# Decoder layer with attention, pooling and expert retrieval: the second norm's output moved from SBUF into PSUM, and the attention scores sent through two banks in turn

## The chip, the cores and the metric

One core of a Trainium2 chip runs the whole kernel. The metric is the device time of one execution in microseconds; of the kernel before there are three runs, with a median of 3578.2 us (3576.3 to 3584.08). A run's profile shows five engines: PE (matmul), DVE (vector), ACT (scalar), POOL (GpSimd) and SP, whose queue issues plain loads and stores. PEld is PE's weight load.

## What is computed

One layer of a decoder for 1040 prompt positions (16 of them learned) and 32 new tokens of 8 sample sequences. All in float32:

```python
h = rmsnorm(x, norm1_g)
q, k, v, p = split(h @ w_in)                       # q, k normed and rotated
s = einsum(q, k) * 64 ** -0.5                      # 4 heads, 2 components each
a = softmax(s[:, 0]) - lam * softmax(s[:, 1])      # causal
x = x + concat([rmsnorm(a @ v) * c, pool_mix(p)]) @ w_out
h2 = rmsnorm(x, norm2_g)
sc = (h2 @ w_query) . sub_keys                     # 8 heads, 2 x 128 keys
eidx, gate = top16 of the 16 x 16 best sums, softmax
act = gelu(einsum('td,thkd->thk', h2, w_u[eidx])) * gate
x = x + einsum('thk,thkd->td', act, w_v[eidx])
```

Each token picks 8 x 16 = 128 of 16384 experts; each expert is one row of 1024 floats in w_u and one in w_v.

## The kernel before

The tokens make up 9 tiles of 128 rows (the last has 48). A head section computes q, k, v and the pooling for all tiles, and folds w_query and sub_keys into one matrix. Then a main loop runs over tiles t and picks k = 0 to 127, and in each step does two things side by side: the expert work of tile t (g_step) and a slice of the attention and routing of tile t + 1 (a_part).

*The expert work of a pick.* POOL gathers one row per token of w_u (gather_u, L549) and one of w_v (gather_v, L556) into a ring of five slots, always in the order u(k+1), v(k); a gather moves 128 rows of 4 KB. DVE multiplies the u row with h2 and adds up (g_step, L1453, one custom instruction over 128x1024), ACT makes gelu, times gate, and a diagonal matrix (L997 to L1018), PE multiplies the diagonal with the v row and adds into Y (L833). u_free and v_free give the slot's halves back to POOL: the first after the gelu, the second after PE's matmuls. The last tile's 128 picks are folded into 64 steps. h2 of the tile at work stands in SBUF, in h2c; it is made once per tile in promote (L1442) from x1n, r2 and g2w.

*The order.* Each engine has its own in-order program, and a class Plan says at which step k an engine does which piece of a_part: `head0 + headw * h + offset` for head h, with offsets for scores (PE), scale (DVE), exp (ACT), combine (DVE), flip (PE), evac (ACT) and values (PE). After the heads come att, squares, norm, the projection (one step per matmul), x1, its flips, the routing (32 steps), take (ACT copies a quarter of the routing scores), top_part (DVE, the choosing of the 16 best: 40 units over `tops` steps), gate, and promote_lo, which copies the first half of the next tile's row numbers to where POOL reads them and releases idx_lo. POOL waits for idx_lo at pick 0 of a tile. The softmax of the gates ends two steps after gate and releases a_over, on which SP's queue loads the mask and q of the tile after (L452, L453). Before: att at step 44, top from 77, gate at 121, promote_lo at 122.

At the end of a tile (turn) DVE waits for the last v row to land, copies the second half of the row numbers (L1439), makes h2 (L1442), does the first dot, and copies Y out (finish).

*The heads.* PSUM has eight banks: Y two, S0 two, S1 two, T and O one each. Component 0 of the scores goes to S0, component 1 to S1; PE writes both in four steps (scores_of, L657), DVE scales each, adds the mask and takes the minimum (scale_mask, L1169), ACT takes exp in place (L912), DVE combines the two, PE flips the result through T (L685), ACT copies it back (L924), and PE multiplies with V (L698). In the last tile 48 more keys are scored into T (L665). The routing's four quarters use S0 and S1.

Of the kernel before, what the change touches and what calls it, by code (L numbers as in the profile page):

```python
# [32 lines left out]
P = 128  # L33
# [60 lines left out]
class Plan:  # L94
# [31 lines left out]
def plan_of(t):  # L126
    first = Plan(head0=0, headw=4, scores=(0, 0, 0, 0), scale=(0, 0), exp=(0, 0), combine=(2, 2), flip=(2, 2, 2),
                 evac=(2, 2, 2), values=(3, 3, 3, 3), tops=40)
    second = Plan(head0=33, headw=3, scores=(0, 0, 0, 0), scale=(1, 1), exp=(1, 1), combine=(2, 2), flip=(3, 3, 3),
                  evac=(3, 3, 3), values=(4, 4, 4, 4), tops=43)  # L130
    return first if t == 0 else second if t == 1 else Plan()
# [23 lines left out]
def build(nc, x, xT, g1T, w_in, gqk, cs, mt, mst, state, w_pool, b_poolT, scaleT, wqT, skT, g2T, g2b, lams,  # L155
          rows01, w_out, subT, mask, mext, msam, ktc, vc, pages, wu, wv, iota,
          y_all, k_all, v_all, p_last, state_old):
    with ExitStack() as ctx:
# [116 lines left out]
        S = [S0, S1]  # L275
# [5 lines left out]
        route_bank = [S0[:, 0:512], S0[:, 512:1024], S1[:, 0:512], S1[:, 512:1024]]  # L281
# [64 lines left out]
        route_ready, sc_ready = sem("route_ready"), sem("sc_ready")  # L346
        gexp_in, gexp_out = sem("gexp_in"), sem("gexp_out")
# [221 lines left out]
        def _(pe):  # L569
# [76 lines left out]
            def scores_of(h, u, t):  # L646

                c, m = divmod(u, 2)
# [3 lines left out]
                if u == 0:  # L652
                    pe.wait_ge(s_free, n(s_free))
                w = keys_of(t)
                lo, hi = m * 512, min((m + 1) * 512, w)
                if lo < w:
                    mm = pe.matmul(bank_of(c, t)[:, lo:hi], qT[r, h, :], KT3[r, h, lo:hi], start=True, stop=True)  # L657
                    if hi == w and t < LAST:
                        mm.then_inc(s_ready, 1)
                if u == 3 and t == LAST:  # L660

                    pe.wait_ge(t_free, n(t_free))
                    for c in range(2):
# [4 lines left out]
                    pe.sem_inc(s_ready, 2)  # L668
# [112 lines left out]
            def route(u):  # L781
# [5 lines left out]
                mm = pe.matmul(route_bank[q], aT[:, c * P:(c + 1) * P], w_route[:, c, q * 512:(q + 1) * 512],  # L787
# [68 lines left out]
        def _(act):  # L856
# [51 lines left out]
            def exps(c, t):  # L908
# [9 lines left out]
                if c == 1:  # L918
# [10 lines left out]
            def a_part(k, t):  # L929
                at = PLAN[t]  # L930
                for h in range(HEADS):
                    for c in at.head(k, at.exp, h):
                        exps(c, t)
# [44 lines left out]
                for q in range(4):  # L978
                    if k == at.take[q]:
# [3 lines left out]
                        act.activation(work[:, q * 512:(q + 1) * 512], route_bank[q], ACT.Copy, scale=r2)\  # L983
                            .then_inc(act_own, 1)
                        act.wait_ge(act_own, n(act_own))
                        act.sem_inc(sc_ready, 1)  # L986
                        if q == 3:
# [54 lines left out]
        def _(dve):  # L1042
# [116 lines left out]
            def scale_mask(h, c, t):  # L1159

                last = t == LAST
                if c == 0:
                    if h == 0:
                        dve.wait_ge(mask_in, n(mask_in, 16))
                    else:
                        dve.wait_ge(a_used, n(a_used))
# [5 lines left out]
                if last:  # L1172
                    dve.tensor_tensor_reduce(out=[ex0, ex1][c], in0=T[:, c * ROWS8:(c + 1) * ROWS8], in1=emask[:, :],
                                             scale=-(QK ** -0.5), scalar=3e38, op0=ALU.add, op1=ALU.min,
                                             accum_out=nmx[:, 2 + c:3 + c]).then_inc(dve_own, 1)
                    dve.wait_ge(dve_own, n(dve_own, 2))
                    dve.tensor_tensor(nm[:, c:c + 1], nmx[:, c:c + 1], nmx[:, 2 + c:3 + c], ALU.min).then_inc(dve_own, 1)
                dve.wait_ge(dve_own, n(dve_own))
                dve.sem_inc(nm_ready, 1)
                if c == 1:  # L1180
                    dve.sem_inc(s_free, 1)
                    if last:
                        dve.sem_inc(t_free, 1)
# [170 lines left out]
            def a_part(k, t):  # L1354
                at, last = PLAN[t], t == LAST
                for h in range(HEADS):
                    for c in at.head(k, at.scale, h):
                        scale_mask(h, c, t)
# [308 lines left out]
```

## Time and profile before

| | |
|---|---|
| median of 3 runs | 3578.2 us |
| the profiled execution | 3570.07 us |
| its span, first to last instruction | 3568.3 us |
| mean granted clock of TensorE | 0.966 |
| busy PE / DVE / ACT / POOL | 85% / 62% / 40% / 66% |
| bytes read from HBM | 1200.28 MB |

The page divides the span into 40 slices and shows each engine's busy share in tenths. A group of instructions stands under its line of the kernel, its engine, what it writes and reads, the shapes, the count, the busy time and the mean of one in ns, and the idle time of the engine before it with what ended that idle time. "issue" means that the engine waited for nothing that the profile shows. In the timeline each line has the start and the duration in us.

### The profile page before, as it was taken

To read this page: it belongs to the slowest core of one execution; us is meant where nothing else is said; L and a number is where in the kernel's file an instruction comes from. 1 tells how busy PE (TensorE), PEld (TensorE's weight loads), DVE (VectorE), ACT (ScalarE), POOL (GpSimd) and SP (SyncE) were. 2 spreads that over 40 slices of the span, in tenths; PEclk is the share of its full clock that TensorE was granted. 3 is DMA by queue.
4 is the path that set the end of the run, shared out by engine and by line. 5 is a ranking of instruction groups with operands and counts; after the bars stand their busy time and mean duration, and the time that the engine had idled before them with its cause. 6 is when DMAs were issued, how large, how long until landed. Compare 5 with 4: busy or idle time off the path is not lost.

```text
span 3568.3 us, 32021 instructions
## 1 busy us (share of the span) xinstructions
PE 3032.1 (85%) x7602; PEld 1299.3 (36%) x7602; DVE 2194.6 (62%) x5105; ACT 1422.0 (40%) x3904; POOL 2345.8 (66%) x2195
## 2 busy tenths in 40 slices
PE   7999777897898789878987898788978897889777
PEld 3446632332343233333433333243324332344211
DVE  2223277487559655965596549654975497457944
ACT  1121124434543453345334633454346433443333
POOL 0000046777777777777777777777777777567776
PEclk9999799999999999999999999999999999899999
DMA  5224369999999999999999999999999999899999
GB/s 201 83 88 154 124 228 346 354 385 394 406 392 382 397 394 378 380 381 378 377 385 383 370 382 372 381 351 385 382 384 358 383 373 383 278 334 383 379 395 372
DMA packets 342465, 1216.24 MB, mean 341 GB/s; under 512 B 39640, under 2 KB 40024, under 8 KB 342152
## 3 DMA queue, kind: packets, MB, share of 16 engines
q0 software_dynamic: 313344, 1140.99, 83.8%
q1 hardware_dynamic: 27904, 69.11, 5.5%
q10 hardware_dynamic: 1040, 4.19, 0.3%
q8 instruction: 61, 1.00, 0.1%
q14 instruction: 116, 0.95, 0.1%
HBM read 1200.28 MB, written 14.04 MB: 340 GB/s over the span
## 4 chain that ended last, share of the span: by engine, by line
POOL 31%; PE 30%; DVE 16%; issue 12%; ACT 7%; DMA 4%; ACTq 0%; DVEq 0%; SPq 0%; POOLq 0%; PEldq 0%
PE Y L833 13%; POOL big L556 13%; POOL big L549 13%; DVE big L1453 5%; PE Y L589 3%; PE S L589 3%; POOL slot L549 3%; POOL slot L556 3%; ACT L997 2%; DMA slot<-in_wv,idx_c 2%; DVE qpw L1287 2%; PE S L657 2%; PE S L767 2%; DVE qpw L1284 1%; PE S L787 1%
## 5 line engine op out<-in xcount | busy, mean ns | idle before, releaser
L833 PE MATMUL Y<-big,diag 128*128 128x512 f32 (+1 forms) x3540 | 1762.2, 626 | 395.2 <-ACT diag L1018 270.5
L1453 DVE CUSTOM_DVE_ANT_0 big<-big,h2c 128x1024 f32<-128x1024 f32 x885 | 1081.3, 1229 | 570.0 <-DMA big<-in_wu,idx_c 537.7
L549 POOL DMA_INDIRECT big<-in_wu,idx_c x885 | 935.6, 1057 | 549.3 <-issue 264.0
L833 PEld LDWEIGHTS Y<-big,diag 128*128 128x128 f32 (+1 forms) x3540 | 632.6, 191 | 1398.3 <-issue 977.4
L556 POOL DMA_INDIRECT big<-in_wv,idx_c x885 | 952.3, 1076 | 272.4 <-issue 263.8
L997 ACT ACTIVATE gel<-dots 128x1 f32<-128x1 f32 x1088 | 219.1, 201 | 1298.1 <-DVE dots L1453 1249.8
L833 PE MATMUL Y<-slot,diag 128*128 128x512 f32 (+1 forms) x812 | 403.1, 620 | 79.1 <-ACT diag L1018 47.0
L1018 ACT ACTIVATE diag<-ident,amp 128x128 f32<-128x128 f32 x1024 | 411.2, 402 | 34.1
L1014 ACT ACTIVATE amp<-gel,gate_c 128x1 f32<-128x1 f32 x1088 | 320.6, 295 | 130.7 <-ACT gel L997 4.0
L1453 DVE CUSTOM_DVE_ANT_0 slot<-slot,h2c 128x1024 f32<-128x1024 f32 x203 | 249.5, 1229 | 144.3 <-DMA slot<-in_wu,idx_c 137.0
L787 PE MATMUL S<-big,work 128*128 128x512 f32 x576 | 290.8, 595 | 0.9 <-issue 0.9
L549 POOL DMA_INDIRECT slot<-in_wu,idx_c x203 | 222.2, 1095 | 80.6 <-issue 58.6
L556 POOL DMA_INDIRECT slot<-in_wv,idx_c x203 | 216.4, 1066 | 61.9 <-issue 61.6
L833 PEld LDWEIGHTS Y<-slot,diag 128*128 128x128 f32 (+1 forms) x812 | 143.1, 190 | 298.2 <-issue 205.7
L528 POOL TENSOR_TENSOR big<-big 128x1024 f32<-128x1024 f32 x9 | 17.5, 1943 | 244.9 <-DMA big<-in_xT 244.9
L787 PEld LDWEIGHTS S<-big,work 128*128 128x128 f32 x576 | 109.9, 191 | 139.5 <-issue 139.5
L1284 DVE MAX8 qpw<-work 128x8 f32<-128x128 f32 (+1 forms) x432 | 126.6, 327 | 36.6 <-ACTq L986 36.1
L1287 DVE FIND_INDEX8 qpw<-qpw,work 128x8 uint32<-128x128 f32 (+1 forms) x432 | 138.0, 330 | 0.0
L1169 DVE CUSTOM_DVE_ANT_0 work<-S,maskw 128x1024 f32<-128x1024 f32 (+7 forms) x72 | 58.2, 808 | 129.1 <-PE S L657 51.3
L924 ACT ACTIVATE work<-T 128x512 f32<-128x512 f32 (+3 forms) x83 | 44.3, 534 | 195.4 <-PE T L685 157.4
L997 ACT ACT_TABLE_LOAD x88 | 112.9, 1283 | 13.0 <-DVE dots L1453 8.9
L589 PE MATMUL Y<-big 128*128 128x512 f32 x256 | 113.2, 601 | 4.7 <-issue 4.7
(189 smaller groups left out, 2138.0 us busy)
## 6 DMA issues: line engine op xcount, KB each, us to landing
big<-in_wu,idx_c POOLq DMA_INDIRECT x885, 6.3
big<-in_wv,idx_c POOLq DMA_INDIRECT x885, 6.3
big<-in_w_in SPq DMA_DIRECT2D x8, 1024.0 KB, 11.0
big<-in_wqT SPq DMA_DIRECT2D x4, 2048.0 KB, 7.8
big<-in_xT SPq DMA_DIRECT2D x9, 512.0 KB, 3.5
big<-in_x SPq DMA_DIRECT2D x9, 512.0 KB, 4.6
big<-in_mt SPq DMA_DIRECT2D x9, 512.0 KB, 5.3
qp_dram<-big SPq DMA_DIRECT2D x9, 512.0 KB
```

The lines of the kernel that those rows point to most:

```text
L549: pool.indirect_dma_start(ring[s][:, 0:D], None, wu, bass.IndirectOffsetOnAxis(ap=idx_c[:, k:k + 1], axis=0)).then_inc(u_landed[s], 16)
L556: pool.indirect_dma_start(ring[s][:, D:2 * D], None, wv, bass.IndirectOffsetOnAxis(ap=idx_c[:, k:k + 1], axis=0)).then_inc(v_landed[s], 16)
L589: mm = pe.matmul(zbank[q], hxT[par][:, c * P:(c + 1) * P], w_in_sb[:, q, c, :], start=(c == 0), stop=(c == DC - 1))
L657: mm = pe.matmul(bank_of(c, t)[:, lo:hi], qT[r, h, :], KT3[r, h, lo:hi], start=True, stop=True)
L787: mm = pe.matmul(route_bank[q], aT[:, c * P:(c + 1) * P], w_route[:, c, q * 512:(q + 1) * 512], start=(c == 0), stop=(c == DC - 1), skip_g ...
L833: mm = pe.matmul(Y[0:w, m * 512:(m + 1) * 512], diag[:, s * P:s * P + w], ring[s][:, D + m * 512:D + (m + 1) * 512], start=(k == 0), stop= ...
L997: act.activation(gel[:, s:s + 1], dots[:, s:s + 1], ACT.Gelu).then_inc(act_own, 1)
L1014: act.activation(amp[:, s:s + 1], gel[:, s:s + 1], ACT.Copy, scale=gate_c[:, k:k + 1])\
L1018: act.activation(diag[:, s * P:s * P + w], (ident if w == P else fold_id)[:, 0:w], ACT.Copy, scale=amp[:, s:s + 1]).then_inc(diag_ready, 1)
L1284: dve.max(values[:, g, lo:lo + 8], source[:, g, :]).then_inc(dve_own, 1)
L1287: dve.max_index(indices[:, g, lo:lo + 8], values[:, g, lo:lo + 8], source[:, g, :])\
L1453: dot = dve.tensor_tensor_reduce(out=ring[s][:, 0:D], in0=ring[s][:, 0:D], in1=h2c[:, :], scale=1.0, scalar=0.0, op0=ALU.mult, op1=ALU.add ...
```

## The change

h2 moves into the two banks of S1 (named H), and the dot takes it as its first operand. The scores have S0 alone: component 1 first, then component 0, each after the other has been scaled. The scale comes at offsets 3 and 8 (after scores at 0, 1 and at 4, 5), the exps at 4 and 9, the rest of a head three steps later than before; heads still start every nine steps. Everything behind the heads moves by three steps, top_part has 45 steps instead of 44, and so gate comes at 125 and promote_lo at 126. In tile 0 (which carries the attention of tile 1) the heads start every four steps instead of three; there top_part starts at 85 instead of 80, over 40 steps. The attention of the last tile has its extra score matmuls at offset 6 and both exps at 9. The routing uses S0's halves twice, with a new semaphore route_free.

```diff
-    def __init__(self, head0=1, headw=9, scores=(0, 1, 2, 3), scale=(4, 5), exp=(5, 6), combine=(8, 9),
-                 flip=(10, 11, 12), evac=(11, 12, 12), values=(12, 13, 14, 15), tops=44):
+    def __init__(self, head0=1, headw=9, scores=(0, 1, 4, 5), scale=(3, 8), exp=(4, 9), combine=(11, 12),
+                 flip=(13, 14, 15), evac=(14, 15, 15), values=(15, 16, 17, 18), tops=45):
...
+        self.exp_last = (9, 9)
...
-    second = Plan(head0=33, headw=3, scores=(0, 0, 0, 0), scale=(1, 1), exp=(1, 1), combine=(2, 2), flip=(3, 3, 3),
-                  evac=(3, 3, 3), values=(4, 4, 4, 4), tops=43)
+    second = Plan(head0=33, headw=4, scores=(0, 0, 2, 2), scale=(1, 3), exp=(2, 3), combine=(4, 4), flip=(5, 5, 5),
+                  evac=(5, 5, 5), values=(6, 6, 6, 6), tops=40)
+    last = Plan(scores=(0, 1, 4, 6))
...
-        S = [S0, S1]
+        H = S1
...
-        route_bank = [S0[:, 0:512], S0[:, 512:1024], S1[:, 0:512], S1[:, 512:1024]]
+        route_bank = [S0[:, 0:512], S0[:, 512:1024]]
...
-            return S0[:, 512 * c:512 * c + P] if t == 0 else S[c][:, 0:keys_of(t)]
+            return S0[:, 512 * c:512 * c + P] if t == 0 else S0[:, 0:keys_of(t)]
...
             def scores_of(h, u, t):
-                c, m = divmod(u, 2)
+                turn, m = divmod(u, 2)
+                c = 1 - turn
...
-                if u == 0:
+                if m == 0 and (turn == 0 or t > 0):
                     pe.wait_ge(s_free, n(s_free))
...
-                    if hi == w and t < LAST:
+                    if hi == w and (t < LAST or turn == 0):
                         mm.then_inc(s_ready, 1)
...
             def route(u):
...
+                if c == 0 and q >= 2:
+                    pe.wait_ge(route_free, n(route_free))
...
             def exps(c, t):
-                if c == 1:
+                if c == 0:
                     act.sem_inc(exp_ready, 1)
...
             def scale_mask(h, c, t):
-                if c == 0:
-                    if h == 0:
-                        dve.wait_ge(mask_in, n(mask_in, 16))
-                    else:
-                        dve.wait_ge(a_used, n(a_used))
+                if c == 1 and h == 0:
+                    dve.wait_ge(mask_in, n(mask_in, 16))
+                if c == 0 and h > 0:
+                    dve.wait_ge(a_used, n(a_used))
...
-                if c == 1:
+                if c == 0 or t > 0:
                     dve.sem_inc(s_free, 1)
...
             def promote(t, last=False):
-                dve.scalar_tensor_tensor(h2c[:, :], x1n, r2, g2w[:, :], ALU.mult, ALU.mult).then_inc(dve_own, 1)
+                dve.scalar_tensor_tensor(H[:, :], x1n, r2, g2w[:, :], ALU.mult, ALU.mult).then_inc(dve_own, 1)
...
             def g_step(t, k):
-                dot = dve.tensor_tensor_reduce(out=ring[s][:, 0:D], in0=ring[s][:, 0:D], in1=h2c[:, :],
+                dot = dve.tensor_tensor_reduce(out=ring[s][:, 0:D], in0=H[:, :], in1=ring[s][:, 0:D],
```

## Rows read from the trace of the kernel before

**Rows 1.** The slices of the page, 40 in all: busy share of the 16 DMA engines in tenths.

```profile
DMA  5224369999999999999999999999999999899999
```

**Rows 2.** Costliest groups, kept apart by shape: busy us, mean ns | idle before, releasers.

```profile
L1453 DVE CUSTOM_DVE_ANT_0 big<-big,h2c 128x1024 f32<-128x1024 f32 x885 | 1081.3, 1229 | 570.0 <-DMA big<-in_wu,idx_c 537.7 <-DVE sm L1169 5.8 <-DVE work L1390 3.0
...
L549 POOL DMA_INDIRECT big<-in_wu,idx_c x885 | 935.6, 1057 | 549.3 <-issue 264.0 <-DVEq L1480 213.5 <-ACTq L999 71.8
...
L1169 DVE CUSTOM_DVE_ANT_0 work<-S,maskw 128x1024 f32<-128x1024 f32 x16 | 19.6, 1223 | 54.5 <-PEq L668 38.5 <-ACTq L944 10.6 <-PE S L657 5.4
```

**Rows 3.** Timeline of all engines, 1507 to 1519 us: start, duration, instruction.

```profile
1507.90 1.23 DVE L1453 CUSTOM_DVE_ANT_0 big<-big,h2c 128x1024 f32<-128x1024 f32 x1
...
1508.62 1.31 POOL L556 DMA_INDIRECT big<-in_wv,idx_c  x1 [0.30 <-issue]
...
1517.59 1.23 DVE L1453 CUSTOM_DVE_ANT_0 big<-big,h2c 128x1024 f32<-128x1024 f32 x1
...
1518.08 1.55 POOL L549 DMA_INDIRECT big<-in_wu,idx_c  x1 [0.30 <-issue]
```

**Rows 4.** The timeline, 3060 to 3062 us.

```profile
3060.35 1.22 DVE L1169 CUSTOM_DVE_ANT_0 work<-S,maskw 128x1024 f32<-128x1024 f32 x1
...
3060.98 0.94 POOL L549 DMA_INDIRECT big<-in_wu,idx_c  x1 [3.24 <-ACTq L999]
```

**Rows 5.** The timeline, 869 to 872 us.

```profile
869.01 0.94 POOL L549 DMA_INDIRECT big<-in_wu,idx_c  x1 [0.30 <-issue]
869.13 1.23 DVE L1453 CUSTOM_DVE_ANT_0 big<-big,h2c 128x1024 f32<-128x1024 f32 x1 [1.29 <-DMA big<-in_wu,idx_c]
...
870.25 0.94 POOL L556 DMA_INDIRECT big<-in_wv,idx_c  x1 [0.30 <-issue]
...
871.68 1.23 DVE L1453 CUSTOM_DVE_ANT_0 big<-big,h2c 128x1024 f32<-128x1024 f32 x1 [0.85 <-DMA big<-in_wu,idx_c]
```

**Rows 6.** Stretches A:B, us: length, busy us (x) of each engine, PEclk, DMA share, GB/s.

```profile
484.00:857.00 373.00, 300.08 (x664) 118.88 (x664) 281.40 (x751) 154.93 (x445) 280.38 (x258) 0.96 0.97 366
857.00:1206.00 349.00, 298.34 (x676) 120.87 (x676) 235.31 (x551) 156.93 (x440) 267.59 (x259) 0.98 1.01 394
1206.00:3004.00 1798.00, 1550.77 (x3624) 642.22 (x3624) 1205.43 (x2751) 806.20 (x2216) 1378.48 (x1281) 0.97 0.99 379
3004.00:3396.00 392.00, 332.53 (x780) 139.05 (x780) 249.21 (x588) 167.06 (x464) 273.35 (x255) 0.94 0.93 345
2143.00:2256.00 113.00, 93.91 (x207) 36.92 (x206) 109.01 (x307) 39.00 (x127) 87.22 (x82) 1.00 0.99 373
3440.00:3540.00 100.00, 75.73 (x161) 16.50 (x160) 48.10 (x78) 32.19 (x117) 76.23 (x79) 1.00 1.03 409
```

**Rows 7.** DMA issues: out<-in, queue, count, KB each, median us to landing.

```profile
qpw<-qp_dram SPq DMA_DIRECT2D x9, 512.0 KB, 7.4
...
maskw<-in_mask SPq DMA_DIRECT2D x9, 256.0 KB, 6.0
```

**Rows 8.** Waits, 2143 to 2256 us: total us, times, longest us.

```profile
POOL slot L549 <- ACTq L999: 0.9, 1, 0.9
```

**Rows 9.** Waits, 2131 to 2143 us.

```profile
DVE qpw L1284 <- ACTq L986: 3.9, 1, 3.9
```

**Rows 10.** The timeline at the turn to tile 5, 2256 to 2268 us.

```profile
2257.41 0.19 DVE L1425 COPY idx_c<-idx_n 128x64 int32<-128x64 int32 x1
...
2265.23 1.01 POOL L549 DMA_INDIRECT big<-in_wu,idx_c  x1 [0.30 <-issue]
...
2267.24 1.22 DVE L1453 CUSTOM_DVE_ANT_0 big<-big,h2c 128x1024 f32<-128x1024 f32 x1 [1.81 <-DMA big<-in_wu,idx_c]
```

**Rows 11.** The timeline of the first gather and the first dot, 478 to 485 us.

```profile
478.65 1.12 POOL L549 DMA_INDIRECT big<-in_wu,idx_c  x1 [213.54 <-DVEq L1480]
...
483.85 1.23 DVE L1453 CUSTOM_DVE_ANT_0 big<-big,h2c 128x1024 f32<-128x1024 f32 x1 [0.19 <-DVE gate_n L1491]
```

**Rows 12.** Waits, 3004 to 3160 us.

```profile
DVE work L1169 <- PEq L668: 38.5, 4, 11.8
```

More of the change, by code:

```diff
@@ L128, in plan_of @@
                  evac=(2, 2, 2), values=(3, 3, 3, 3), tops=40)
-    second = Plan(head0=33, headw=3, scores=(0, 0, 0, 0), scale=(1, 1), exp=(1, 1), combine=(2, 2), flip=(3, 3, 3),
-                  evac=(3, 3, 3), values=(4, 4, 4, 4), tops=43)
-    return first if t == 0 else second if t == 1 else Plan()
+    second = Plan(head0=33, headw=4, scores=(0, 0, 2, 2), scale=(1, 3), exp=(2, 3), combine=(4, 4), flip=(5, 5, 5),
+                  evac=(5, 5, 5), values=(6, 6, 6, 6), tops=40)
+    last = Plan(scores=(0, 1, 4, 6))
+    return first if t == 0 else second if t == 1 else last if t == LAST else Plan()
 PLAN = [plan_of(t) for t in range(TILES)]
@@ L662, in scores_of @@
                     pe.wait_ge(t_free, n(t_free))
-                    for c in range(2):
+                    for c in (1, 0):
                         r = slice(QK * c, QK * c + QK)
@@ L931, in a_part @@
                 for h in range(HEADS):
-                    for c in at.head(k, at.exp, h):
-                        exps(c, t)
+                    for turn in at.head(k, at.exp if t < LAST else at.exp_last, h):
+                        exps(1 - turn, t)
                     for m in at.head(k, at.evac, h):
@@ L1171, in scale_mask @@
                                          accum_out=low[:, c:c + 1]).then_inc(dve_own, 1)
[L1172 to L1177, printed above, removed]
-                dve.wait_ge(dve_own, n(dve_own))
-                dve.sem_inc(nm_ready, 1)
-                if c == 1:
+                if last and c == 0:
+                    for x in range(2):
+                        dve.tensor_tensor_reduce(out=[ex0, ex1][x], in0=T[:, x * ROWS8:(x + 1) * ROWS8],
+                                                 in1=emask[:, :], scale=-(QK ** -0.5), scalar=3e38, op0=ALU.add,
+                                                 op1=ALU.min, accum_out=nmx[:, 2 + x:3 + x]).then_inc(dve_own, 1)
+                    dve.wait_ge(dve_own, n(dve_own, 3))
+                    dve.tensor_tensor(nm[:, 0:2], nmx[:, 0:2], nmx[:, 2:4], ALU.min).then_inc(dve_own, 1)
+                dve.wait_ge(dve_own, n(dve_own))
+                if not last:
+                    dve.sem_inc(nm_ready, 1)
+                if last and c == 0:
+                    dve.sem_inc(nm_ready, 2)
+                    dve.sem_inc(t_free, 1)
+                if c == 0 or t > 0:
                     dve.sem_inc(s_free, 1)
-                    if last:
-                        dve.sem_inc(t_free, 1)
             def combine(part, t):
@@ L1356, in a_part @@
                 for h in range(HEADS):
-                    for c in at.head(k, at.scale, h):
-                        scale_mask(h, c, t)
+                    for turn in at.head(k, at.scale, h):
+                        scale_mask(h, 1 - turn, t)
                     for part in at.head(k, at.combine, h):
```

13 lines of the change are left out of this document (8 added, 5 removed).

## The prediction, made before the run

> **What bounds the kernel now.** I read the slices of the page first, then the costliest groups, then POOL and DVE side by side in time, then the spans of single stretches. From slice 7 on the DMA line stands at 9 [rows 1], which invites the verdict "bound by DMA". The groups say where to look instead: POOL's gather instruction takes 1057 ns on average, each followed by 0.30 us of issue, and two are needed per pick (one row of wu, one of wv); the idle time before them is nearly all "issue", so POOL hardly waits for anybody [rows 2]. 2 x (1.06 + 0.30) = 2.72 us per pick is about the pace of the kernel.
>
> In time the reason shows. The gather that starts at 1508.62 takes 1.31 us and the one at 1518.08 takes 1.55; each starts while a dot of L1453 runs. The dot of 1517.59 ends 0.74 us after the gather's start, and 1.55 - 0.94 = 0.61 us is what the gather is over its shortest time: the gather stands still until the dot is nearly over [rows 3]. A DVE instruction that reads PSUM does not do this: the gather of 3060.98 starts 0.63 us into a scaling of L1169 (scores from PSUM, mask from SBUF), has 0.59 us of it still ahead, and takes 0.94 [rows 4]. The dot reads two SBUF tiles, the scaling one.
>
> What lies under POOL? Around 869 us POOL issues undisturbed every 1.24 us, that is 2.49 per pick, yet two dots that wait for their row start 2.55 us apart [rows 5]. So the DMA engines have a floor of their own a little above POOL's, 2.56 us per pick; 1.049 MB in 2.56 us is 410 GB/s, and the best long stretch shows 409 against 379 for the middle of the run, at a DMA share of 1.03 and 0.99 [rows 6]. A share near 1 is therefore not the same as the floor.
>
> **The change, term by term.** The unit is one tile of 128 picks, from turn to turn.
>
> *The dot.* in0 is now h2 in PSUM, in1 the gathered row. Nearest row for its length: the scaling of 128x1024 from PSUM, 1223 ns, against 1229 for the dot [rows 2]. I take 1229; both ends differ by under 7 us over 1088 dots. The Trainium skill, page "VectorE: DVE Perf Modes", section on the TRN2 errata, gives an instruction a fixed 120 cycles from PSUM and 58 from SBUF, which would be 65 ns more per dot. No such difference stands in the two rows; by the page the sum would come out some 23 us later (an estimate: 45 dots in each of 8 stretches that DVE bounds).
>
> *POOL.* The hold by dots goes; POOL falls to 2 x (0.94 + 0.30) = 2.49 us per pick, below the DMA floor. The next limit is the floor: 128 x 2.56 = 327.7 us. The per-tile transfers on SP's queue (qp, x and y of 512 KB each, mask of 256) share the engines: 1.83 MB at 409 GB/s is 4.5 us [rows 7]. Together 332.2.
>
> *What DVE keeps.* The choosing of experts (top_part) is bound by DVE. From 2143 to 2256 us, 42 dots long, DVE is busy 109.0 of 113 us [rows 6], it never waits for a row, and POOL waits for a free slot once, 0.9 us [rows 8]. These 42 steps stay at 113, 5.5 over the floor. The plan keeps the units' density (40 units in 45 steps instead of 44). Ahead of it DVE waits 3.9 us for the first routing scores [rows 9]; project, x1, route and take all move three steps together, so that stays: 9.4 us.
>
> *The turn.* promote_lo moves from step 122 to 126, gate and the end of top_part with it. Before, the copy of the new indices ran at 2257.41 and POOL asked for the next tile's first row at 2265.23, 7.8 us later. In the new place it comes behind the dot at 2267.24, so at about 2268.5: POOL stands some 3.3 us, with gather_v of pick 127 queued behind it, and DVE's promote waits for just that row [rows 10]. From a standstill the first row needs 5.2 us from POOL's start to its dot [rows 11]; behind u126 still come v125, u127 and v126, 3.84 us of transfers, plus the one in question. 1.2 + 0.2 + 0.3 + 5.2 = 6.9 against 5.1 leaves a hole of about 2 us: I take 2, with 0 and 8 as ends (8: the 9.4 us by which DVE lags at step 126 lose their cover, because the five slots can no longer fill ahead). The mask and qp loads go out at step 127 instead of 123. qp needs 7.4 us [rows 7] and PE asks for it at step 1, behind the turn, h2 and one pick; I cost that at nothing, under that cover. Were it late, PE's matmuls for the picks behind it would stand, then v_free. On SP's queue only y_out stands behind these loads, and it is released later anyway.
>
> *Scores in turn.* PE's second component now waits for s_free from the scaling of the first. Behind that wait stand PE's matmuls of the next pick, and ACT and POOL behind their v_free. The scaling comes at step 3, PE's next scores at 4, and PE runs behind DVE, so I cost the wait at nothing; its cover is that lag. The scaling is two and three steps behind its scores instead of one. In tile 7 (attention of the last tile) four scalings wait 38.5 us together for the small score matmuls into T [rows 12]; the first component is now announced without them. Tile 7 takes 392 us, 32 more than the mean of tiles 2 to 6 (1798 / 5 = 359.6) [rows 6]. I take back 20 of these: part of the wait is hidden by the ring, and the flips into T still alternate with ACT.
>
> Routing in two halves: q=2 waits for ACT's first evacuation, eight steps earlier; nothing. h2 written to PSUM: once per tile, nothing.
>
> *Sum.* One tile: 332.2 + 9.4 + 2 + 2 (a choice: tile 1, the least held one, takes 349, which is 7.4 over the first two terms, and part of that is hold and turn) = 345.6. Tiles 2 to 6 take 1798 us [rows 6]: five are 1728, so -70. Tile 1: 349 to 345.6, -3.4. Tile 7: the common gain of 14 and the 20 above, 392 to 358, -34. Tile 0 (373 us, DVE busy 281) keeps its DVE-bound start, and its head plan has twice the switches between exp and gelu: -12. The last half tile already runs at 409: 0. Sum -119.4. The profiled execution took 3570.1 (span 3568.3): 3450.7. It stands 8.1 below the median of the runs, so the forecast for the median is 3459.
>
> **Rivals.**
>
> *A. POOL gets no shorter, or DMA is the bound already.* For it: the DMA share of 0.99 everywhere. Then only the plan's part of tile 7 comes off, 20 to 32 us: about 3578 - 26 = 3552. Against: rows 3 to 6 together, the floor at 409 and the scaling that holds nobody. The Trainium skill, page "SBUF — State Buffer", section "Who interferes with whom", says that a two-input tensor_tensor was seen not to stall such a DMA, since writing descriptors needs only the write port (it calls this inferred). By that sentence this rival would be the case; the 0.61 us of the trace disagree, and agree with the same section's other rule, that two SBUF inputs hold a GpSimd instruction that reads SBUF. Chance 0.10.
>
> *B. The turn empties the ring (slower).* Place: POOL's wait for idx_lo, now released at step 126. If DVE arrives there 9.4 us late, every slot is drained: 5.2 us to the first dot, then promote, 1.3 us of h2, and five picks of 2.56 to fill again, some 20 us per turn. 8 x 20 = 160 instead of my 16: 3459 + 144 = 3603. It decides from about 17 us per turn ((119.4 + 16) / 8). For: the copy is now behind the last unit of top_part by only two steps. Against: u127, v125 and v126 are still under way, and POOL would need to stand far longer than the 3.3 us worked out above. Chance 0.09.
>
> *C. More than forecast.* Everything but DVE's 5.5 us is hidden: tiles 1 to 6 at 337.7 (-121), tile 7 at 343 (-49), tile 0 at 347 (-26), -196 in all: 3382. For: DVE has dots of 1.2 us to catch up with between the stretches. Against: 113 us of DVE that nothing shortens. Chance 0.06 beyond the forecast's range.
>
> **How the numbers follow.** Forecast 0.70: its ends are 3382 (case C) and 3533 (the turn at 8, so tiles at 351.6: -40 for tiles 2 to 6, +3 for tile 1, -8 for tile 7 with nothing from the plan, none in tile 0). A 0.10, B 0.09, C 0.06; 0.05 for things that cancel. A measurement here tells 0.2% (7 us) from nothing. Faster: 0.70 + 0.10 + 0.06 = 0.86; same 0.05; slower 0.09. The range of 8 in 10 takes the forecast's ends, the lower cut to 3390, and A's time: 3390 to 3555.
>
> **What would show it.** Right: POOL's gathers at 0.94 to 0.96 us; POOL waiting for slots (ACTq) instead of "issue" alone; GB/s near 400 outside the choosing stretch, which stays at 113 us per 42 dots; tiles 1 to 6 alike near 346; the wait of L1169 for PEq gone. Wrong: gathers still near 1.06 (A); a gap before the first gather of each tile of 10 us and more (B); dots above 1.28 us (the page's rule); tiles 1 to 6 still growing with their keys, which would mean that the heads' steps, not the gathers, set them.

## The result: less than half of the gain that was forecast, and the profile after

The kernel before takes 3577.25 us (median of 4 runs beside those of the changed one), the changed kernel 3526.14 us (3518.58 to 3529.86): a ratio of 0.9857, 95% interval 0.9827 to 0.9887. The forecast was 3459 us, range 3390 to 3555: the sign was right and the range held it, but 51 us came instead of 118, 43% of the gain. The profiled execution took 3522.5 us (span 3520.7) where the sum of the forecast gave 3450.7, so 72 us are to be found.

The changed page's DMA slices, to be held against [rows 1]:

```profile
DMA  5224459898999999999999999999999999899999
```

The eighth and the tenth slice (616 to 704 and 792 to 880 us, nearly all of it in tile 0) fell from 9 to 8: DMA has more idle time there than before. Next the costliest groups, kept apart by shape, against [rows 2] (L1464 is the dot, L552 the gather of wu, L1177 the scaling):

```profile
L1464 DVE CUSTOM_DVE_ANT_0 big<-S,big 128x1024 f32<-128x1024 f32 x885 | 1078.5, 1224 | 559.0 <-DMA big<-in_wu,idx_c 526.5 <-DVE sm L1177 8.5 <-DVE work L1401 3.0
L552 POOL DMA_INDIRECT big<-in_wu,idx_c x885 | 843.2, 953 | 724.6 <-ACTq L1008 233.1 <-issue 224.3 <-DVEq L1491 208.7
...
L1177 DVE CUSTOM_DVE_ANT_0 work<-S,maskw 128x1024 f32<-128x1024 f32 x16 | 19.6, 1224 | 54.5 <-PE S L662 28.0 <-PEq L673 26.4
```

The gather is 953 ns instead of 1057. Beside its fixed 0.30 us of issue it now waits 233.1 us for ACTq (ACT's sequencer: the slot of the ring is not free yet), where [rows 2] had 71.8. The dot has not become longer by reading PSUM. So the part of the forecast about POOL came true, and something else now keeps the slots.

Where, the stretches from first dot to first dot of the tiles show (the columns of [rows 6]): tile 0, tile 1, tiles 2 to 5, tile 6, tile 7:

```profile
480.60:870.90 390.30, 305.41 (x663) 120.73 (x664) 282.64 (x751) 165.60 (x453) 244.20 (x258) 0.95 0.93 349
870.90:1218.00 347.10, 301.98 (x678) 120.67 (x676) 235.83 (x550) 156.87 (x440) 242.08 (x257) 0.97 1.00 392
1218.00:2615.30 1397.30, 1225.07 (x2873) 505.31 (x2872) 962.15 (x2201) 640.32 (x1772) 972.04 (x1025) 0.98 1.00 390
2615.30:2970.10 354.80, 313.25 (x754) 131.29 (x752) 244.57 (x550) 163.32 (x444) 244.75 (x257) 0.98 0.99 384
2970.10:3350.10 380.00, 326.35 (x782) 136.22 (x780) 249.41 (x584) 156.40 (x456) 245.73 (x258) 0.95 0.95 359
```

| stretch | before [rows 6] | forecast | after | with three edits (below) |
|---|---|---|---|---|
| tile 0 | 373.0 | 361 | 390.3 | 371.2 |
| tile 1 | 349.0 | 345.6 | 347.1 | 345.8 |
| tiles 2 to 6 | 1798.0 | 1728 | 1752.1 | 1730.3 |
| tile 7 | 392.0 | 358 | 380.0 | 367.4 |

The misses: 29 us in tile 0, 1.5 in tile 1, 24 in tiles 2 to 6, 22 in tile 7; the start and the last half tile came out 4.6 shorter than before. Together that is the 72. (The expectations below count tiles from POOL's first gather instead: by the trace 387.1, 348.7, 354.9 and 379.5 us for tiles 0, 2, 6 and 7.)

One timeline of the changed kernel, 1196 to 1222 us, the turn to tile 2, shows both what was gained and what was lost:

```profile
1199.96 0.69 DVE L1318 TENSOR_TENSOR work<-work,qpw 128x512 f32<-128x512 f32 x1
1200.01 1.45 POOL L552 DMA_INDIRECT slot<-in_wu,idx_c  x1 [0.30 <-issue]
...
1201.40 1.22 DVE L1464 CUSTOM_DVE_ANT_0 big<-S,big 128x1024 f32<-128x1024 f32 x1
1201.76 0.94 POOL L559 DMA_INDIRECT big<-in_wv,idx_c  x1 [0.30 <-issue]
...
1209.08 0.19 DVE L1436 COPY idx_c<-idx_n 128x64 int32<-128x64 int32 x1
...
1209.60 0.94 POOL L552 DMA_INDIRECT big<-in_wu,idx_c  x1 [6.89 <-DVEq L1442]
...
1216.19 0.19 DVE L1450 COPY idx_c<-idx_n 128x64 int32<-128x64 int32 x1 [3.44 <-DMA slot<-in_wv,idx_c]
```

The gather of 1201.76 starts 0.36 us into a dot and takes 0.94; the one of 1200.01 starts under L1318, which still reads two SBUF tiles, and takes 1.45. Taking each gather's time over the shortest one: of 941 that started under a dot before, 700 were longer by over 0.06 us; of 912 now, none. The extensions of over 0.06 us together fell from 281 to 29 us. But at 1202.70 POOL is done and has to stand 6.89 us for the copy of the new indices.

### The profile page after: what moved, and what is told of

It reads as the page before. It is cut to its first block, busy times and chain, and to the rows that moved or that the text cites. A ratio compares the mean times of both kernels' runs of the same rounds, so it can differ in the third digit from the quotient of the medians.

```text
span 3520.7 us, 32063 instructions
## 1 busy us (share of the span) xinstructions
PE 3016.9 (86%) x7602; PEld 1288.5 (37%) x7602; DVE 2197.6 (62%) x5101; ACT 1419.2 (40%) x3904; POOL 2085.5 (59%) x2195
## 4 chain that ended last, share of the span: by engine, by line
PE 33%; DVE 32%; DMA 10%; POOL 10%; issue 8%; ACT 7%; DVEq 0%; ACTq 0%; SPq 0%; POOLq 0%; PEldq 0%
PE Y L840 15%; DVE big L1464 11%; DMA big<-in_wv,idx_c 6%; DVE qpw L1298 4%; POOL big L552 4%; POOL big L559 4%; PE S L772 3%; PE Y L592 3%; DMA big<-in_wu,idx_c 3%; PE S L592 3%; DVE qpw L1295 3%; DVE slot L1464 3%; DVE work L1304 2%; PE S L794 2%; ACT L1006 2%
## 5 line engine op out<-in xcount | busy, mean ns | idle before, releaser
L1464 DVE CUSTOM_DVE_ANT_0 big<-S,big 128x1024 f32<-128x1024 f32 x885 | 1078.5, 1224 | 559.0 <-DMA big<-in_wu,idx_c 526.5
L552 POOL DMA_INDIRECT big<-in_wu,idx_c x885 | 843.2, 953 | 724.6 <-ACTq L1008 233.1
L559 POOL DMA_INDIRECT big<-in_wv,idx_c x885 | 837.6, 946 | 292.2 <-issue 251.0
L1464 DVE CUSTOM_DVE_ANT_0 slot<-S,slot 128x1024 f32<-128x1024 f32 x203 | 248.4, 1224 | 115.8 <-DMA slot<-in_wu,idx_c 108.5
L552 POOL DMA_INDIRECT slot<-in_wu,idx_c x203 | 194.0, 956 | 93.6 <-issue 50.6
L559 POOL DMA_INDIRECT slot<-in_wv,idx_c x203 | 191.8, 945 | 63.5 <-issue 58.6
L1295 DVE MAX8 qpw<-work 128x8 f32<-128x128 f32 (+1 forms) x432 | 126.9, 329 | 44.1 <-ACTq L993 43.6
L1177 DVE CUSTOM_DVE_ANT_0 work<-S,maskw 128x1024 f32<-128x1024 f32 (+7 forms) x72 | 58.2, 809 | 126.3 <-PE S L662 96.8
L592 PE MATMUL S<-big 128*128 128x512 f32 x256 | 111.2, 592 | 0.0
```

The lines of the kernel that those rows point to most:

```text
L552: pool.indirect_dma_start(ring[s][:, 0:D], None, wu, bass.IndirectOffsetOnAxis(ap=idx_c[:, k:k + 1], axis=0)).then_inc(u_landed[s], 16)
L559: pool.indirect_dma_start(ring[s][:, D:2 * D], None, wv, bass.IndirectOffsetOnAxis(ap=idx_c[:, k:k + 1], axis=0)).then_inc(v_landed[s], 16)
L592: mm = pe.matmul(zbank[q], hxT[par][:, c * P:(c + 1) * P], w_in_sb[:, q, c, :], start=(c == 0), stop=(c == DC - 1))
L1295: dve.max(values[:, g, lo:lo + 8], source[:, g, :]).then_inc(dve_own, 1)
L1464: dot = dve.tensor_tensor_reduce(out=ring[s][:, 0:D], in0=H[:, :], in1=ring[s][:, 0:D], scale=1.0, scalar=0.0, op0=ALU.mult, op1=ALU.add, ...
```

## The experiments

Each differs from the changed kernel (3526.14 us, 0.9857), or from the experiment named, by the edit shown, and is given with its median and its ratio to the kernel before on the same chip. Line numbers in them shift by up to 4.

**1. The dot reads SBUF again, the new plan stays.**

```diff
-        H = S1
+        H = h2c
```

> The changed kernel with one thing undone: h2 stands in SBUF again and the dot reads two SBUF tiles; the new plan of the heads' steps stays. Theory (the dot's two SBUF inputs hold the gathers, and the PSUM read ends that): POOL's gathers go back from 950 to 1050 to 1070 ns on average, and the time to 3565 to 3600 us, no better than the kernel before. Rival 1 (the plan made the 51 us, the place of h2 little): the time stays at 3545 or under with gathers at 1050 and more. Rival 2 (the length of the gathers has nothing to do with where the dot reads): the gathers stay at 950.

Measured 3595.22 us, 1.0036 (1.0005 to 1.0066). Its groups by shape:

```profile
L1464 DVE CUSTOM_DVE_ANT_0 big<-h2c,big 128x1024 f32<-128x1024 f32 x885 | 1084.3, 1229 | 659.0 <-DMA big<-in_wu,idx_c 629.3 <-DVE sm L1177 7.4 <-DVE work L1401 3.0
L559 POOL DMA_INDIRECT big<-in_wv,idx_c x885 | 977.8, 1105 | 274.9 <-issue 265.9 <-PE Y L840 9.0
L552 POOL DMA_INDIRECT big<-in_wu,idx_c x885 | 946.5, 1070 | 555.6 <-issue 257.4 <-DVEq L1491 213.6 <-ACTq L1008 55.3
```

The gathers are back at 1070 and 1105 ns (742 of the 957 under a dot extended), and "issue" is again most of what they wait for. The operands of the dot, which the change also swapped, stay swapped here, so their order is not the cause. So the place of h2 is worth 1.0036 - 0.9857, some 64 us, and the new plan, with the hold still there, costs 0.36% (0.05 to 0.66), some 13 us: the change is a gain and a loss together. Rivals 1 and 2 fall. Without the hold the plan costs more, as POOL's wait for the copy of the new indices shows, in the changed kernel and here:

```profile
POOL big L552 <- DVEq L1442: 58.4, 8, 9.9
...
POOL big L552 <- DVEq L1442: 29.3, 8, 7.7
```

In the profiled execution the loss lies in tile 0 (485.5 to 886.2 us, 400.7 against 373.0 in [rows 6], with the same hold) and tile 1 (355.7 against 349.0).

**2. The new indices copied as soon as they are there.**

```diff
-        self.promote = self.gate + 1
+        self.promote = self.top + tops // 2
...
     last = Plan(scores=(0, 1, 4, 6))
+    last.promote = last.top + 44
```

> The changed kernel with the copy of the first half of the new indices moved from two steps before the turn to the step behind its own last unit (some 23 steps earlier; in the last tile, where all of them are needed, from step 126 to 124). Theory (the stand of POOL at each turn is on the path, and I put it at 2 us where it is more): POOL's wait of 6.9 us for that copy vanishes in seven turns of eight, the steps on either side of the turn no longer swing between 1.4 and 5 us, and the time falls by 3 to 6 us per turn, to 3485 to 3505 us. Rival (DVE is behind there anyway, so the stand costs what I took or less): POOL's wait goes but the time stays within 3512 to 3530.

Measured 3493.53 us, 0.9762 (0.9722 to 0.9801). In its waits of 1200 to 1214 us, the same turn, no wait for the copy stands any more; in the whole run one of 3.0 us is left. Its stretches tile 1, tiles 2 to 5, tile 6:

```profile
870.80:1214.20 343.40, 297.33 (x677) 119.99 (x676) 235.75 (x551) 156.54 (x440) 241.75 (x257) 0.99 1.01 396
1214.20:2593.40 1379.20, 1214.64 (x2873) 501.51 (x2872) 961.20 (x2200) 639.86 (x1772) 971.02 (x1025) 0.99 1.01 395
2593.40:2944.50 351.10, 310.62 (x753) 130.59 (x752) 244.54 (x551) 162.88 (x444) 244.80 (x257) 0.99 1.00 388
```

Tiles 1 to 6 are each 3 to 6 us shorter (tiles 2 to 5 together by 18.1, 4.5 on average): the stand of POOL was on the path.

**3. Tile 0's heads with both components side by side in S0.**

```diff
-    second = Plan(head0=33, headw=4, scores=(0, 0, 2, 2), scale=(1, 3), exp=(2, 3), ..., tops=40)
+    second = Plan(head0=33, headw=3, scores=(0, 0, 0, 0), scale=(1, 1), exp=(1, 1), ..., tops=43)
...
-            return S0[:, 512 * c:512 * c + P] if t == 0 else S0[:, 0:keys_of(t)]
+            return S0[:, 512 * c:512 * c + keys_of(t)] if t <= 1 else S0[:, 0:keys_of(t)]
...
-                if m == 0 and (turn == 0 or t > 0):
+                if m == 0 and (turn == 0 or t > 1):
...
-                if c == 0 or t > 0:
+                if c == 0 or t > 1:
```

> The changed kernel with the second plan (attention of the second tile, 256 keys, in the first tile's picks) put back to both components at once: their scores stand side by side in the two banks of S0, one table switch and one round between PE and DVE per head, three steps per head. Theory (the forecast's miss in tile 0 is this plan's two rounds per head): the first tile falls from 388 to 355 to 362 us, and the run to 3493 to 3502. Rival (the first tile is slow because its gathers and top_part collide, whatever the heads do): the first tile stays at 380 or over, and the run at 3518 to 3530.

Measured 3509.52 us, 0.9805 (0.9769 to 0.9841), an interval that still touches the changed kernel's; tile 0 itself takes 370.1 instead of 390.3 us: a gain of 20 where 26 to 33 were expected (the run missed its 3493 to 3502 too), and far more than the rival's (this plan also copies the indices at step 124 instead of 126; experiment 2, which takes the stand away, gave tile 0 3.6 us). The waits in the heads' steps, 577 to 664 us of the kernel before (total us, times, longest):

```profile
DVE work L1169 <- PE S L657: 16.3, 4, 5.0
POOL big L549 <- ACTq L999: 13.6, 8, 2.5
```

the same stretch of the changed kernel:

```profile
DVE work L1177 <- PE S L662: 33.1, 8, 5.9
POOL big L552 <- ACTq L1008: 30.3, 12, 5.1
```

and 577 to 654 us of experiment 3:

```profile
POOL big L552 <- ACTq L1008: 21.0, 9, 3.9
DVE work L1177 <- PE S L662: 16.0, 4, 4.9
```

With the scores in turn DVE waits eight times instead of four, about 4 us each, and POOL's wait for a slot doubles. Putting them side by side takes most of this back. But it takes back a second thing as well: with one exp per step instead of two, ACT changes twice as often between exp and gelu, and each change loads a table. ACT's loads in the same stretches, in the changed kernel and in experiment 3:

```profile
L1006 ACT ACT_TABLE_LOAD x9 | 11.5, 1283 | 0.5
...
L919 ACT ACT_TABLE_LOAD x8 | 10.3, 1283 | 0.1
...
L1006 ACT ACT_TABLE_LOAD x6 | 7.7, 1283 | 0.4
...
L919 ACT ACT_TABLE_LOAD x4 | 5.1, 1283 | 0.1
```

In the changed kernel they lie on the chain that ended last, as in these two pieces of it:

```profile
621.27 1.28 ACT L919
...
623.19 1.28 ACT L1006
```

From dot 33 to dot 56, around the heads, tile 0 takes 85.9 us in the changed kernel and 73.1 in experiment 3 (73.9 before); on the chain are 16 such loads with 19.3 us in the one and 8 with 6.8 in the other. So the rounds and the switches are both suspects for these 13 us, and no run takes back the one without the other. The other 7 of the 20 us lie behind the heads: some 4 up to dot 127, where the choosing has 40 steps in the changed kernel and 43 here, and some 3 at the turn. In what is left (370.1 against 361 forecast) stand the four waits that the kernel before had too.

**4. The last tile's plan eased.**

```diff
-    last = Plan(scores=(0, 1, 4, 6))
+    last = Plan(scores=(0, 1, 4, 7), scale=(3, 9), combine=(11, 12), evac=(14, 15, 16),
+                values=(16, 17, 18, 18))
+    last.exp_last = (10, 10)
```

> The changed kernel with only the last tile's plan eased: the small score matmuls into T one step later, the second scaling at step 9 instead of 8, its exp at 10, the evacuation of the last flip one step later, values from step 16. Theory (in tile 7 PE, ACT and DVE wait for each other inside one step for the flips into T): the waits of the scaling for PE's T matmuls (26 us now) fall under 12, tile 7 falls from 379.5 to 364 to 372 us, the run to 3510 to 3519. Rival (tile 7 is long for the amount of work in its heads, not for the order of steps): the waits move elsewhere and tile 7 stays over 376, the run within 5 us of 3526.

Measured 3523.04 us, 0.9844 (0.9808 to 0.9879): no difference that the runs tell. Tile 7 is 374.1 instead of 380.0. DVE's waits in tile 7 of the changed kernel, where [rows 12] had 38.5 us:

```profile
DVE work L1177 <- PEq L673: 26.4, 4, 10.1
DVE sm L1202 <- ACTq L926: 12.4, 4, 3.3
...
DVE work L1177 <- PE S L662: 11.4, 3, 4.2
```

and of experiment 4:

```profile
DVE sm L1204 <- ACTq L928: 18.0, 4, 4.5
DVE work L1179 <- PEq L675: 16.7, 4, 6.4
```

The two waits for PE fall from 37.8 to some 17 us, the one for the exps grows from 12.4 to 18.0, and tile 7 gains 6 us: less than the theory asks, a little more than the rival.

**5. Edits 2, 3 and 4 together.**

> The three edits that made the changed kernel faster, together: the early copy of the indices, the first tile's heads side by side in S0, the eased plan of the last tile (its copy of the indices at step 124). Theory (they are separate costs; the first tile's turn is in two of the gains, some 5 us): 3526 - 33 - 17 - 3 + 5, so 3470 to 3488 us, tile 0 at 358 to 367, tiles 1 to 4 at 344 to 347, tile 7 at 368 to 374. Rival (a common floor under them, DMA's: what one edit frees the next can't take): 3490 or more.

Measured 3470.26 us, 0.9697 (0.9672 to 0.9722). Tile 0, tile 1, tiles 2 to 5, tile 6, tile 7:

```profile
481.10:852.30 371.20, 297.32 (x662) 118.66 (x663) 282.28 (x751) 155.08 (x445) 244.88 (x259) 0.96 0.97 367
852.30:1198.10 345.80, 298.38 (x676) 119.60 (x675) 235.92 (x550) 156.67 (x440) 242.58 (x258) 0.99 1.01 396
1198.10:2578.20 1380.10, 1216.06 (x2873) 501.52 (x2872) 960.94 (x2200) 640.28 (x1772) 971.88 (x1025) 0.99 1.01 395
2578.20:2928.40 350.20, 312.50 (x753) 131.21 (x752) 244.51 (x550) 163.00 (x444) 243.34 (x257) 0.98 1.00 389
2928.40:3295.80 367.40, 318.60 (x783) 133.61 (x782) 249.82 (x585) 157.61 (x456) 244.71 (x256) 0.98 0.97 370
```

The gains add up (the time is at the lower end of the expected 3470 to 3488), so they are separate costs. 107 of the 119 us of the forecast's sum are there once the new plan's own costs are out.

**6. On top of 5, the scaling and all behind it one step later in tiles 1 to 6.**

```diff
-... scale=(3, 8), exp=(4, 9), combine=(11, 12), flip=(13, 14, 15), evac=(14, 15, 15), values=(15, 16, 17, 18), tops=45
+... scale=(4, 9), exp=(5, 10), combine=(12, 13), flip=(14, 15, 16), evac=(15, 16, 16), values=(16, 17, 18, 19), tops=44
```

> All three edits, and in tiles 1 to 6 everything from the first scaling on one step later (scaling at 4 and 9 of a head, flips from 14). Theory (DVE's scaling waits for scores because PE runs two steps behind, 21.8 us in tile 6 of the kernel with early indices; one more step covers it): tile 6 falls from 351 to 341 to 346 us, tile 5 by 2 to 4, the run 8 to 15 us under the kernel with all three edits. Rival (with 1024 keys PE has more work per head than nine picks take: its busy time is 2.9 of 3.1 us per pick there): tile 6 stays within 4 us, the run within 6 us.

Measured 3469.45 us, 0.9699 (0.9670 to 0.9729), the same as 5: the rival's case. In tile 6 of experiment 5 DVE waits for scores:

```profile
DVE work L1180 <- PE S L665: 19.5, 7, 5.6
```

In tile 6 of experiment 6 this wait is down to 0.2 us, and tile 6 takes 348.7 us instead of 350.2. A wait of 19.5 us, taken away, was worth no more than 1.5, which is within the scatter of a tile (see experiment 8). Its steps 16 to 32 did gain 3.6 us, to 45.4 with PE busy for 44.1 of them; the rest of the tile gave 2 back.

**7. On top of 5, the last tile's heads ten steps apart.**

```diff
+    last = Plan(headw=10, scores=(0, 1, 4, 7), scale=(3, 9), combine=(12, 13), flip=(14, 15, 16),
+                evac=(15, 16, 17), values=(17, 18, 19, 19), tops=41)
```

> All three edits, and the last tile's heads 10 steps apart instead of 9, its combine, flips and values one step later, its choosing of experts in 41 steps instead of 45. Theory (tile 7 is long because ACT, DVE and PE wait for each other inside a head, 18 us of it for exps asked for one step after their scaling): tile 7 falls from 373 to 358 to 367 us. Rival (the amount of PE's work in tile 7 sets it, and a denser choosing gives back what the heads gain): tile 7 stays at 370 to 378 us.

Measured 3481.38 us, 0.9727 (0.9698 to 0.9757), 11 us worse than 5. Tile 7 takes 380.0 us instead of 367.4. That is over both expectations. Of the 12.6 us 2.8 have come up by dot 56, behind the heads, and 8.7 more by dot 127, in the stretch with the choosing in 41 steps instead of 45. So more room between the heads did not help them, and the denser choosing is the likelier cause of most of the loss; no run has the one edit without the other.

**8. Every score matmul twice in two attentions.**

```diff
+                    for again in range(2 if t in (3, 7) else 1):
```

> The changed kernel with every score matmul made twice (the same result) in two attentions: that of the fourth tile (512 keys, lies in tile 2 of the picks: some 9 us more for PE) and that of the eighth (1024 keys, tile 6: 18 us more for PE, the 18.0 us that these matmuls take there now). Theory (PE's amount of work bounds the heads' steps from 896 keys on and has room below): tile 2 grows from 348.7 by 3 us at most, tile 6 from 354.9 by 14 to 20. Rival 1 (DVE's wait for scores is on the path in every tile, whatever PE's load): tile 2 grows by 7 to 10. Rival 2 (the scores are covered by PE's lag, as I wrote in the forecast): neither grows by more than 4.

Measured 3532.19 us, 0.9868 (0.9838 to 0.9898). The score matmuls of PE in tile 2 and in tile 6:

```profile
L663 PE MATMUL S<-KT,qpw 64*128 64x512 f32 x32 | 15.8, 615 | 0.0
...
L663 PE MATMUL S<-KT,qpw 64*128 64x512 f32 x64 | 31.7, 615 | 0.0
```

(9.0 and 18.0 us in the changed kernel.) Tile 2 grew by 0.4 us for 6.8 of added work, tile 6 by 7.4 for 13.7. (Tiles 1 and 5, which the edit leaves alone, are 3.1 and 2.7 us longer in this trace: a tile scatters by some 3 us from trace to trace.) None of the expectations holds for both: in tile 2 the work is covered, in tile 6 half of it shows. The stretches of steps 16 to 32 in tile 2 and tile 6 say why, first of the changed kernel, then of experiment 8:

```profile
1261.10:1304.00 42.90, 39.68 (x102) 16.13 (x100) 25.18 (x49) 26.98 (x66) 30.12 (x33) 1.00 1.03 410
2656.70:2705.60 48.90, 45.58 (x135) 20.80 (x134) 28.67 (x48) 31.20 (x71) 32.89 (x35) 1.00 1.01 394
...
1264.50:1307.30 42.80, 41.75 (x110) 17.96 (x108) 25.11 (x48) 26.75 (x66) 29.98 (x32) 1.00 1.03 409
2664.90:2720.00 55.10, 53.31 (x152) 24.28 (x153) 28.54 (x51) 32.04 (x72) 33.18 (x35) 1.00 0.96 349
```

Sixteen picks with 512 keys go at 410 GB/s with 39.7 us of PE, and 2 us more for PE leave their time as it was; with 1024 keys PE is busy for 45.6 of 48.9 us, more than the 42.9 that the sixteen picks took with DMA as the bound, and 7.7 us more for PE make them 6.2 us longer. There PE's work sets the pace, and the wait of DVE for scores that experiment 6 took away was a sign of it more than a cost of its own.

**9. On top of 2 and 3, the last tile's 48 extra keys left out.**

```diff
-                if u == 3 and t == LAST:
+                if False:
...
-                last = t == LAST
+                last = False
```

(the last two lines in scaling, exp and combine alike, and the flip and the value matmul of these keys too.)

> The kernel with the three edits (3470 us, tile 7 at 368.7), in which the last tile's attention leaves out its 48 extra keys (their scores into T, scalings, exps, flip and values) and so goes by the common plan: the price of that work. Theory (what makes tile 7 longer than tile 6 is that work and the waits it brings): tile 7 at 346 to 352 us, as tile 6, the run at 3448 to 3455. Rival (tile 7 is long for another reason, say the choosing of the folded last tile or the loads of its plan): tile 7 stays over 360.

Measured 3451.8 us, 0.9661 (0.9636 to 0.9687). Tile 7:

```profile
2927.20:3276.50 349.30, 311.44 (x755) 130.96 (x754) 246.93 (x553) 163.18 (x444) 243.51 (x256) 0.99 1.00 389
```

349.3 us, like tile 6. All that makes tile 7 long hangs on these keys and the plan made for them: 18 us with the eased plan. Against experiment 5 PE's busy time falls by only 7 us, DVE's by 3; the rest is waiting. All of it lies in the first 41 dots, those of the heads, in experiment 5 and here:

```profile
2928.40:3058.60 130.20, 108.83 (x297) 46.22 (x296) 72.98 (x147) 63.95 (x173) 79.19 (x82) 0.97 0.92 348
...
2927.20:3038.30 111.10, 99.64 (x268) 42.42 (x266) 69.82 (x115) 69.27 (x162) 76.87 (x80) 1.00 1.01 391
```

PE is busy for 84% of the one stretch and 90% of the other. The granted clock of TensorE is at its upper level, 2.4 GHz, throughout the second, and for parts of the first at the lower, 1.2 GHz (in the changed kernel its mean over these dots is 0.89). What share of the 18 us is the clock's no run tells.

**10. On top of 5, the second half of the indices copied at step 8 instead of in the turn.**

```diff
+                    if t > 0 and k == 8:
+                        promote_hi(t)
```

(with the wait for the last row of wv, which leaves the turn.)

> The kernel with the three edits, and the copy of the second half of the new indices, with its wait for the last row of wv, moved from the turn to step 8 behind it. Theory (DVE's stand at the turn for that row, 3 to 4 us, is still on the path in seven turns): 1 to 2.5 us per turn, the run at 3452 to 3463. Rival (DMA's pace hides it, since DVE has nothing to do before the next row anyway): the run within 5 us of 3470.

Measured 3471.68 us, 0.9714 (0.9690 to 0.9738), within 5 us as the rival says, but the edit had next to nothing to take away. In the changed kernel DVE stands for the last row 24.4 us in seven turns; in experiment 5, with the early copy, 1.5 us in one. So this run does not tell what such a stand would cost.

**11. On top of 5, both parts of combine at step 12 in the last tile.**

```diff
-    last = Plan(scores=(0, 1, 4, 7), scale=(3, 9), combine=(11, 12), evac=(14, 15, 16),
+    last = Plan(scores=(0, 1, 4, 7), scale=(3, 9), combine=(12, 12), evac=(14, 15, 16),
```

> The kernel with the three edits, and in the last tile both parts of combine at step 12 (the first one step later), so that ACT has one more step for its four exps. Theory (DVE's 18 us of waits for these exps in tile 7 are on the path): they fall under 8 us, tile 7 falls from 368.7 to 358 to 364 us. Rival (one of several waits in a ring of waits: the next one takes its place): tile 7 at 365 or more.

Measured 3465.79 us, 0.9687 (0.9660 to 0.9714), not to be told from 5. Tile 7 stays at 367.6; the wait for the exps falls from 18.0 to 12.4 us (not under 8) and the tile's time doesn't move: the rival.

**12. On top of 11, tile 0's heads four steps apart, the scaling two and three steps behind the scores.**

```diff
-    second = Plan(head0=33, headw=3, scores=(0, 0, 0, 0), scale=(1, 1), exp=(1, 1), combine=(2, 2), ..., tops=43)
+    second = Plan(head0=33, headw=4, scores=(0, 0, 0, 0), scale=(2, 3), exp=(3, 3), combine=(4, 4), ..., tops=40)
```

(flip at 5, evac and values at 6 instead of 3, 3 and 4.)

> The kernel with the three edits and both parts of combine at step 12 in the last tile (3465.8 us), whose first tile's heads stand four steps apart as in the changed kernel, but with both components side by side in S0 and asked for at once, scaled two and three steps later, one table switch per head. Theory (tile 0's heads cost what they do because a round between PE and DVE is asked back after one step; one round per head with two steps of room costs little): tile 0 falls from 368 to 350 to 361 us, the run to 3447 to 3460. Rival (the table switches and the choosing before and behind set tile 0, the room doesn't matter): tile 0 stays at 364 or more and the run within 5 us.

Measured 3467.08 us, 0.9692 (0.9666 to 0.9717): no gain. Counted between first gathers tile 0 fell from 367 to 361 us, between first dots it stays at 370.4 (370.8 in 11). At dot 80 it is 5.7 us ahead of 11, at dot 127 1.5: what the heads gained was lost again in the choosing, which has 40 steps here and 43 there. Five kernels (5, 6, 10, 11 and 12) stand at 3466 to 3472 us, 3% under the kernel before and 1.6% under the changed one.

## Why the prediction came out at less than half, step by step

**The hold by the dot, POOL's pace, the floor of DMA: right.** Experiment 1 turns nothing but the place of h2 and gets the hold back. The Trainium skill's sentence, page "SBUF — State Buffer", section "Who interferes with whom", that a two-input tensor_tensor was seen not to stall such a DMA, does not hold here: 742 of 957 gathers under the dot are extended, and 34 of 34 under L1318, a plain tensor_tensor. Nor does a longer dot show, as the Trainium skill's page "VectorE: DVE Perf Modes", section on the TRN2 errata (120 fixed cycles from PSUM, 58 from SBUF), would have it: 1224 ns against 1229. The choosing takes 112.6 us for dots 84 to 126 of tile 2 in the changed kernel, where I said 113. The floor is also near where I put it: tiles 2 to 5 of experiment 5 take 345.0 us each, and 332.2 + 9.4 + 2 + 2 was 345.6. That it came so near is in part luck, for one of the 2 was for a turn that experiment 5 no longer has, and the other, a choice, comes out at 3.4. That DMA is the bound there rests on its 410 GB/s and on experiment 8; no run eases DMA. Rival A fell. One reading was loose: of the 549.3 us of idle time in [rows 2] only 264.0 are issue; 213.5 are the first gather's wait for the head section, and 71.8 were waits for a slot even then.

**The turn: wrong, 2 us for 4.5.** Experiment 2 takes 4.5 us off each of tiles 2 to 5 (1397.3 to 1379.2). The failed step is "POOL stands some 3.3 us". I took the moment at which POOL asks (2265.23) from the trace of before [rows 10], where the hold kept POOL behind DVE. Freed of it, POOL asks earlier, while DVE comes out of the choosing as late as ever: it stands 6.89 us. Experiment 1 bears this out: in the same plan with the hold back POOL stands 2.6 to 3.6 us in each turn but the first, just what I had worked out. My upper end of 8 us named a case of this kind, and I set it aside. Tiles 1 to 5 came out 16 us over the forecast (347.1 and 1397.3 against five times 345.6); 12 of these are the turn (22 us by experiment 2 where I had 10), the other 4 I can't place. It was rival B's place, at a quarter of its price.

**Scores in turn: wrong where I wrote "I cost the wait at nothing; its cover is that lag".** PE's lag behind DVE covers PE's wait for s_free, but it is the same lag that makes the next scores late for DVE, and DVE's wait I didn't cost at all. In tile 0, with one step between scores and scaling, that is 33.1 us of waits instead of 16.3, and the tile got 17 us longer where I had it 12 shorter. Experiment 3 gives 20 of these 29 us back, so it is the plan of tile 0 that cost them. That term of -12 also took twice the switches between exp and gelu for a discount of 2 us on the common gain of 14; on the chain around the heads the loads take 19.3 us where they took 6.9 before. Which of the two, the rounds between PE and DVE or the switches, made how much of it stays open (experiment 3 takes both back). In tile 6, with nine steps per head and no more switches than before, the wait for scores costs 1.5 us at most (experiment 6).

**Tile 7: wrong, 20 us taken back for 5.** Tile 7 was 29.8 us longer than tile 6 before (392.5 against 362.7 from dot to dot) and is 25.2 longer now. I read the 38.5 us of [rows 12] as the price, most of which an earlier announcement would save. The wait fell to 26.4, a new one for the scores came up (11.4), and the one for the exps stayed (12.4, and 15.2 before). Experiments 4 and 11 show the same again: one wait shrinks, and the tile gains little or nothing. Experiment 9 shows that the work on the 48 keys, with the plan made for it, holds the whole difference, and not the place of one step; how 7 us of PE's work and 3 of DVE's become 18 stays open. Of the 22 us that the tile missed 13 are its own, and 9 it shares with tile 6.

**A term that was missing: PE.** Tile 6 was forecast like tile 2, and is 5.5 us longer than tiles 2 to 5 on average (354.8 against 1397.3 / 4 = 349.3). With 1024 keys PE's own work per head is over what DMA takes for the picks beside it (experiment 8). The forecast named the sign of it, tiles that still grow with their keys, but no price.

The sum of it: 29 in tile 0, 22 in tile 7 (its turn among them), 16 in tiles 1 to 5 (12 of them their turns), 9 in tile 6, of which 5.5 are PE's load, less the 4.6 at both ends: 72. The order that I gave the terms was upside down: the term with the largest number (POOL) was right to a few us, and the three that I closed with "nothing", 2 and a share of a wait held the error.

## What to carry to other kernels

When an engine is freed of a hold, its moments in the old trace are no longer its moments: work out anew who comes first at each handover, above all at those that the change moves. A lag that covers one engine's wait is the wait of the engine on the other side of the round: cost both. And a wait in a list is a price only if removing it leaves no other wait in its place; in a ring of three engines the total work of the ring, or leaving the work out, says more than the largest wait.

## What the runs showed of the hardware that was not expected

The hold is not the dot's alone. In the changed kernel the 29 us of extensions that are left belong to other DVE instructions that read SBUF alone. All 34 gathers that start under L1318 (a tensor_tensor with two SBUF inputs) are extended, as the one of 1200.01; of 39 under the MAX8 of L1295 and 27 under the TENSOR_REDUCE of L1321 (one input each) none is. But one SBUF tile is enough in L1208, which multiplies it by a column: 7 of the 15 gathers that start under it are extended, by up to 0.49 us, for instance

```profile
2725.18 0.75 DVE L1208 TENSOR_SCALAR work<-work,sm 128x1024 f32<-128x1024 f32 x1
2725.32 1.43 POOL L559 DMA_INDIRECT big<-in_wv,idx_c  x1 [0.30 <-issue]
```

So the number of SBUF inputs alone does not decide it. One input from PSUM beside one from SBUF is enough to end the hold, in the dot (0 of 912) as in the scaling [rows 4]. And it costs the dot nothing: 1224 ns against 1229.
